# Adding the mask of a windowed attention with VectorE in PSUM, not with identity matmuls on TensorE

### What is the reference?

```python
rel = c_idx - BLOCK - a_idx                                    # (BLOCK, 3*BLOCK)
mask = (jnp.abs(rel) <= WINDOW)[None] & in_seq[:, None, :]
s = jnp.einsum("bnqhgd,bnkhd->bnhgqk", qb, kb, preferred_element_type=jnp.float32) * scale
s = jnp.where(mask[None, :, None, None], s, -jnp.inf)
m = jnp.maximum(jnp.max(s, axis=-1, keepdims=True), sk)        # sk: a sink logit of each head
p = jnp.exp(s - m)
denom = jnp.sum(p, axis=-1, keepdims=True) + jnp.exp(sk - m)
o = jnp.einsum("bnhgqk,bnkhd->bnqhgd", (p / denom).astype(v.dtype), vb)
```

### What was edited?

The identity matmuls of the mask are left out, and the score matmul ends its accumulation itself. VectorE adds the mask to the side blocks in the PSUM bank, one instruction for a head, before it takes the maxima. The key blocks stand in the bank by block number modulo 3, so the two side blocks are not always neighbours; `sides` gives their slice and the place of their masks, and the mask is stored as previous, next, previous block. A semaphore `s_msk` orders the adds before the maxima. To have a semaphore for it, the load of the final gain now counts on `d_zero`.

```diff
+    def sides(n):
+        if n == 0:
+            return slice(1, 2), P
+        if n == NB - 1:
+            return slice(0, 1), 0
+        return (slice(1, 3), slice(0, 3, 2), slice(0, 2))[n % 3], (P, 0, P)[n % 3]
...
-            wpe.wait_ge(d_mask, 32)
             for h2 in range(2):
                 bk = mix.take(s_exp, 8 * n + 2 * pp + h2 + 1)
...
-                pe.matmul(bk[:, 0:w1].rearrange("p (a b) -> p a b", b=P), q, qkv[:, 0:len(kb), k0:k0 + P], start=True, stop=False)
-                side = [(s_, k) for s_, k in kb if k != 1]
-                for s_, k in side:
-                    i = pe.matmul(bk[:, s_ * P:(s_ + 1) * P], ident[:], mask[:, k * P:(k + 1) * P], start=False, stop=(s_, k) == side[-1])
+                i = pe.matmul(bk[:, 0:w1].rearrange("p (a b) -> p a b", b=P), q, qkv[:, 0:len(kb), k0:k0 + P], start=True, stop=True)
             i.then_inc(s_sc, 1)
...
             wdve.wait_ge(s_sc, 4 * n + pp + 1)
+            wdve.wait_ge(d_mask, 32)
+            side, m0 = sides(n)
+            for h2 in range(2):
+                sc = at["sc", n, pp, h2][:, 0:384].rearrange("p (a b) -> p a b", b=P)[:, side, :]
+                m = mask[:, m0:m0 + P * sc.shape[1]].rearrange("p (a b) -> p a b", b=P)
+                dve.tensor_tensor(sc, sc, m, ALU.add).then_inc(s_msk, 1)
+            wdve.wait_ge(s_msk, 8 * n + 2 * pp + 2)
             for h2 in range(2):
                 hh = 2 * pp + h2
                 i = dve.tensor_reduce(a[:, 0, hh:hh + 1], at["sc", n, pp, h2][:, 0:w1], AX.X, ALU.max)
...
-            wdve.wait_ge(d_gfin, 16)
+            wdve.wait_ge(d_zero, 48)
...
+    mask = np.concatenate([mask[:, 0:P], mask[:, 2 * P:], mask[:, 0:P]], axis=1)
```

### What does the profiler show before the change?

How to read it: one execution, slowest core, us unless ns; L and a number is a source line. 1 busy time by engine, 2 the same in 40 slices (tenths; PEclk the granted TensorE clock), 3 DMA queues, 4 the chain that set the end, 5 groups by cost and what they waited for, 6 DMA issues and landing times.

```text
span 1959.0 us, 30683 instructions; the slowest of 8 cores (1940.2 to 1959.0 us)
## 1 busy us (share of the span) xinstructions
PE 1798.1 (92%) x9908; PEld 921.9 (47%) x10088; DVE 1089.6 (56%) x2413; ACT 731.7 (37%) x1597; POOL 112.2 (6%) x206
## 2 busy tenths in 40 slices
PE   8999997666676999999999999999999999999997
PEld 5555556543333444444444444444444444444443
DVE  6565665465544554664566476646645664653442
ACT  6454541144532343333334343433333343432210
POOL 1000100000000000000000000000000000000000
PEclk9999996588888999999999999999999999999999
DMA  8568643885018988843554474447435643644542
GB/s 190 123 166 210 182 129 127 281 216 160 6 27 125 204 198 235 235 142 108 171 184 129 109 235 140 124 135 230 143 110 155 200 129 107 210 129 124 193 145 102
DMA packets 188874, 307.00 MB, mean 157 GB/s; under 512 B 117846, under 2 KB 152200, under 8 KB 169383
## 3 DMA queue, kind: packets, MB, share of 16 engines
q1 hardware_dynamic: 183231, 272.14, 45.8%
q0 software_dynamic: 4768, 31.66, 9.8%
q10 hardware_dynamic: 720, 1.23, 0.2%
HBM read 254.25 MB, written 65.10 MB: 163 GB/s over the span
## 4 chain that ended last, share of the span: by engine, by line
PE 77%; DMA 7%; DVE 6%; issue 4%; ACT 3%; SPq 2%; POOL 1%; DVEq 0%; ACTq 0%; POOLq 0%
PE pair L684 13%; PE pair L657 13%; PE pair L668 12%; PE pair L407 10%; PE pair L546 5%; PE pair L563 5%; DMA arena<-arena 2%; PE pair L526 2%; PE pair L524 2%; PE pair L500 2%; PE pair L390 2%; PE pair L470 2%; DVE small L1064 2%; PE pair L532 2%; ACT arena L837 1%
## 5 line engine op out<-in xcount | busy, mean ns | idle before, releaser
L657 PE MATMUL pair<-arena 128*128 128x512 bf16 x1369 | 330.0, 380 | 3.8 <-DVE arena L1149 1.6
L668 PE MATMUL pair<-arena 128*128 128x512 bf16 x1378 | 329.3, 379 | 1.7
L684 PE MATMUL pair<-arena 128*128 128x512 bf16 x1371 | 317.8, 379 | 2.1 <-issue 0.2
L1108 DVE TENSOR_TENSOR arena<-pair,arena 128x512 f32<-128x512 f32 x192 | 129.3, 689 | 221.5 <-PE pair L526 78.3
L1064 DVE TENSOR_REDUCE small<-pair 128x1 f32<-128x384 f32 (+1 forms) x256 | 128.6, 544 | 204.4 <-PE pair L473 204.0
L795 ACT ACTIVATE arena<-pair,small 128x384 bf16<-128x384 f32 (+1 forms) x256 | 144.7, 570 | 228.1 <-DVE small L1068 227.2
L831 ACT ACTIVATE arena<-arena 128x1024 bf16<-128x1024 f32 x87 | 92.0, 1058 | 358.0 <-DVE arena L1108 335.8
L910 ACT ACTIVATE arena<-pair 128x512 f32<-128x512 f32 x176 | 104.7, 595 | 302.5 <-PE pair L657 243.9
L407 PE MATMUL pair<-arena 128*128 128x512 bf16 (+1 forms) x997 | 214.1, 356 | 2.6 <-DVE arena L1005 1.2
L657 PEld LDWEIGHTS pair<-arena 128*128 128x128 bf16 x1408 | 136.9, 98 | 162.0 <-issue 3.6
L668 PEld LDWEIGHTS pair<-arena 128*128 128x128 bf16 x1408 | 135.3, 98 | 151.9 <-issue 0.3
(11 more groups left out here) (116 smaller groups left out, 1985.3 us busy)
## 6 DMA issues: line engine op xcount, KB each, us to landing
arena<-s_gu SPq DMA_DIRECT2D x77, 1024.0 KB, 5.0
arena<-x SPq DMA_DIRECT2D x64, 512.0 KB, 7.6
arena<-s_wd SPq DMA_DIRECT2D x28, 1024.0 KB, 5.0
out<-arena SPq DMA_DIRECT2D x32, 512.0 KB, 8.3
arena<-w_gate_up POOLq DMA_DIRECT2D x11, 1024.0 KB, 11.0
s_gu<-arena SPq DMA_DIRECT2D x11, 1024.0 KB, 8.8
arena<-s_wd SPq DMA_DIRECT2D x14, 768.0 KB, 4.3
s_y<-arena SPq DMA_DIRECT2D x4, 2058.0 KB
```

What stands on the lines that cost most here:

```text
L657: i = pe.matmul(bank[2 * (c % 2)][:], w4[:, 0, k, (c % 2) * P:(c % 2 + 1) * P], hTf[:, k, :], start=(k == 0), stop=(k == KC - 1))
L668: i = pe.matmul(bank[2 * (c % 2) + 1][:], w4[:, 1, k, (c % 2) * P:(c % 2 + 1) * P], hTf[:, k, :], start=(k == 0), stop=(k == KC - 1))
L684: i = pe.matmul(bank[t][:], actT[:, c, t * P:(t + 1) * P], w3[:, c - c0, :], start=(c == 0), stop=(c == NFC - 1))
L1108: dve.tensor_tensor(xa, bk[:], xa, ALU.add).then_inc(done, 1)
```

### How long did it take before?

| | us |
|---|---|
| time, median of 3 runs | 1965.37 (1958.94 to 1967.7) |
| time of the profiled execution | 1959.99 |
| span of its slowest core | 1959.0 (others from 1940.2) |
| TensorE matmul busy | 1798.1 (92%) |
| TensorE weight load busy | 921.9 (47%) |
| VectorE busy | 1089.6 (56%) |
| ScalarE busy | 731.7 (37%) |

### Faster or slower?

The edit cost 1.2% of the run time.

The changed kernel took 1987.53 us (median of 4 runs, 1981.55 to 1992.35), 1.0124 times the kernel before, with an interval of [1.0085, 1.0163]: some 24 us slower, where 20 us faster had been forecast. In some executions the cores of one die show a lower clock and the kernel takes some per cent longer; the medians here can include such slow executions and the ratios leave them out, so runs are compared by their ratios, of which 0.01 is about 20 us.

A forecast was written before the change was run, and what follows sets the result against it. TensorE was taken to bound the kernel where attention is interleaved with the feed-forward. Savings of 23 + 3 us less 6 us of delay gave 20 us: 1945 us predicted, 8 times in 10 between 1928 and 1966.

The forecast's parts named there:

- TensorE sets the time in the windows, so its saving comes off nearly whole: From about 800 us on, TensorE is nearly always busy; four mask matmuls fewer save 0.22 us a head pair, 23 us.
- The price on VectorE, 0.9 us a pair: VectorE's two adds per pair of heads: 0.41 us each plus a semaphore of about 0.1, some 14 us per 160.
- The delay mostly fits; I give back 6 us: Behind the adds, score banks free over 2 us early and VectorE's 0.84 us idle absorb most delay; 6 us lost.
- Busy shares as room: From about 800 us on: TensorE busy 157.50 of 160 us, VectorE 95.59, rising to about 110 with the adds.
- Stages before the windows: The 24 pairs of heads before 800 us, where TensorE waits more: 3 us won of their 5.
- The named way to a slower end: Late exponentials or feed-forward products, by VectorE's order, cost TensorE a quarter microsecond net in 128 pairs: about 1997 us; chance 0.10.

### Why was the prediction wrong?

The main cause: VectorE's two adds put 0.87 us into a chain that TensorE waits on, once for each of 128 pairs of heads, and cost 40 to 45 us, more than the 16 to 20 us that the identity matmuls were worth. With the mask left out altogether the kernel took 1941.75 us (0.9897 of the kernel before), with the mask added by both engines 2005.68 us (1.0206), with VectorE's adds alone, the change, 1987.53 us (1.0124).

- **TensorE sets the time in the windows, so its saving comes off nearly whole: right in kind, a little too large.** Predicted were 23 us in the feed-forward windows and 3 before them; the windows begin at about 565 us, not at 800 as the prediction says, but its 104 pairs are the right count for them. Two mask matmuls held TensorE for 0.11 us, and a full window had 3.4 us less TensorE work after the change. Leaving the mask out altogether was worth 20 us, and shortened each of windows 1 to 5 by 2.6 us; 0.9 came back as idle time before the cross-attention's transposes, since TensorE arrives there earlier than what it waits for. Convolution, steps and the first window gained nothing. The Trainium skill, in "TensorE: Matmul & The Clock Gate", section "Wait — 56ns, not 53.3ns?", gives 55.6 ns from start to start for 128 columns at the full clock; the trace agrees, with 0.11 us for two.

- **The price on VectorE, 0.9 us a pair: right.** The adds took 0.423 us each (median), and the maxima began 0.87 us after the first add. VectorE's busy time rose by 12.0 us a window of 179, where 14 in 160 had been estimated.

- **"The delay mostly fits; I give back 6 us": this step failed.** The term measured 40 to 45 us. The prediction looked at one thing that waits behind the exponentials, the score bank, and found 2 us of room; it took VectorE's 0.84 us of idle time before the maxima as room too. But that idle time was a wait for the scores themselves, and the adds cannot start before it ends. And a score bank is not what TensorE needs first. In the same orders stand, right behind the first pair of a block, other tasks: in the windows ScalarE scales the rows of the cross-attention's tile only after that pair's two exponentials, and TensorE's next transposes need those rows. This wait had no room: in the kernel before, TensorE already stood there 20.7 us in 23 waits, which its table of waits showed, 12.6 of them in the windows. After the change it was 39.7 us, 31.4 of them in the windows. Giving only the first pair of each block back to TensorE, in the windows, took the kernel with the adds in the windows from 1.0087 to 0.9967 of the time before; by estimate the first pair's adds made 17.7 of the 20.9 us that all adds cost in five of the windows. The Trainium skill, in "PSUM — Partial Sum Buffer", section "Engine vs sequencer instructions", says that the queues of ScalarE and VectorE are strictly first in, first out; the trace agrees for ScalarE: with VectorE's variance put ahead of the adds, the factor for the scaling was ready at 1734.43 us, and ScalarE began the scaling, which belongs to another tile, only at 1737.12, behind the pair's exponentials.

- **Busy shares as room: wrong.** The prediction set TensorE's 157.50 of 160 us against VectorE's 95.59, about 110 with the adds. VectorE was busy 106.47 us of a whole window of 178.70, and 118.50 of 179.80 afterwards, so the adds fitted by share. Shares say nothing of who waits at the moment when the adds run.

- **Stages before the windows: wrong side.** The prediction counted 3 us won there. In the convolution VectorE's evictions and the attention share one order, and TensorE at half its clock waits for those evictions (9.3 us on one core, where it was 3.6): the stage went from 59.4 to 65.8 us. The steps, the stage just before the windows, went from 125.1 to 132.7. With the adds kept out of these stages they took 60.5 and 126.0.

- **The clock, not foreseen: a smaller part.** After a wait of 2.19 us before the transposes, the next 3.71 us of one core ran at a granted clock of 0.54, mostly 1.2 GHz for 2.4, and four matmuls took the 1.9 us of eight. Of 40 such waits, 14 had a fall behind them. All falls in windows 1 to 5 cost 3.6 us a core, where it was 0.6 before, and none were left there once the first pair was TensorE's again.

- **The named way to a slower end was the right one.** It was late exponentials through VectorE's order, with 1997 us, and it was put at one chance in ten. The measured price of the adds, 40 to 45 us over 128 pairs, is 0.31 to 0.35 us a pair: 36% to 40% of the 0.87 reached the end. Less what the matmuls saved it is 0.19 us a pair (24 us over 128), where that way had reckoned with 0.25.

What stays open: what closing a single wait is worth. In windows 1 to 5 the changed kernel takes 4.3 us a window more than the kernel without any mask, and TensorE's waits nearly account for it: 2.4 us before the cross-attention's transposes, 0.9 before scores, and 0.7 by the lower clock. But these do not simply come off. With VectorE's variance and ScalarE's scaling for the cross-attention put ahead of the first pair's adds and exponentials, the wait before the transposes was almost gone (0.5 us per window), yet the kernel took 1.0091 of the time before, while TensorE now waited 10.9 us for score banks that late exponentials free (3.7 with the change alone) and 11.0 us for feed-forward products (none of note). The delay has several ways to TensorE, and closing one opened the next. The steps lose 7.6 us to the adds, since without adds there it is gone; TensorE idles 5.5 us more in them and 5.5 us more of its clock are not granted, but what starts this was not followed.

### What carries over to other kernels?

Before moving work from a busy engine to one with idle time, follow the instruction's own order: list everything that stands behind the new work on that engine and on the engines that it releases, and look in the table of waits for the busy engine's waits on any of it; a wait that is already positive there has no room at all. Idle time in front of the place is only room if the new work could start in it. When such a move does not pay, move only those repetitions that have nothing urgent behind them: here three pairs of four in the windows gave 0.9967 of the time before, all four 1.0087.

### What did the runs show of the hardware?

An add of 128x256 fp32 from PSUM into PSUM took 0.423 us on VectorE, while the two 128x128 bf16 identity matmuls that it stands for held TensorE for 0.11 us: the move saves a quarter of what it costs, so by this estimate it pays only if three quarters of the added time stay hidden. And of 40 idle times of 2.19 us in the middle of dense work, 14 had TensorE's lower clock behind them and 26 had not; in the case shown above the next 3.71 us ran at 0.54, so that one late instruction was paid twice.
